# The passage into the third block reordered, and its recurrence's two directions run at an offset

### Which function is being tuned?

```python
x = x + (jax.nn.silu(gat) * val) @ w_down[l]          # end of the second layer (l = 1)

u_lat = modulate(rmsnorm(h_lat, norm_mix_g[l]), m_lat[0], m_lat[1])   # x * (1 + scale) + shift
u_ctx = modulate(rmsnorm(h_ctx, norm_mix_g[l]), m_ctx[0], m_ctx[1])
a_lat, b_lat, gates_lat = jnp.split(u_lat @ w_in, split_at, axis=-1)
a_ctx, b_ctx, gates_ctx = jnp.split(u_ctx @ w_in, split_at, axis=-1)
ob_ctx, state_b = run_b(b_ctx, zeros_b)               # context first, from a zero state
ob_lat, _ = run_b(to_col_major(b_lat, rows), state_b) # then x, its tokens read by column

def rwkv_branch(cols, s0, ...):                       # cols: 1920 columns
    cols = cols + (bidir_shift(cols) - cols) * mu     # mean of both neighbours, mixed in
    r, k, v, w_lo, a_lo, g_lo = jnp.split(cols, ...)  # 3 x 512, then 128 + 128 + 128
    w_log = -softplus(-(w0 + einsum(tanh(w_lo), w2))) - 0.5     # per direction
    iclr = sigmoid(a0 + einsum(a_lo, a2))                       # per direction
    kk = l2norm(heads(k * k_k))
    y, s_fin = rwkv7_scan(both_dirs(r_h), ..., s0)    # S_t = S_{t-1}(diag(w) + a b^T) + v k^T
```

### Which lines change?

- **Context early.** Its load, the three other loads, its norm and its transposes are written into the second layer's feed-forward (`context_rows`, one round after each column pair from the second on). The transposes use bank 7, which that loop leaves free. The states' clearing and the gains go there too.
- **x normalised half by half** after the second layer as after the first.
- **The projections part by part.** The 384 low-rank columns come first, then the keys' 512, then the two others. For each slab the context's two tiles are projected, x's two tiles follow, and the shift of that part is written behind them. No `settle` stands between: each step waits for the marks of what it reads. The stream of slabs is in the new order.
- **The last two slabs beside the first preparation.** After the keys' part come tanh, sigmoid and the key sums; projections of the other two slabs and their shifts (`other_products`) then alternate with the rounds of `prep_unit(0, d)`. The store of uT is no longer waited for by every engine, only by ScalarE before it writes over uT.
- **The recurrence.** The two directions run through all four units without meeting; direction 1 begins with eight empty rounds. A chain waits in its place for its preparation, a preparation for the unit two before.

In the diff the removed step-by-step passage is cut, as are unchanged lines:

```diff
-    out += [KD * 512] * 3 + [KD * 384]
+    out += [KD * 384] + [KD * 512] * 3
...
+                    if l == 1 and i == 1:
+                        context = context_rows(p)
+                    if l == 1 and i >= 1:
+                        next(context, None)
...
-                    if l + 1 < DEPTH:
-                        normed[m] = row_norm(m, added)
+                    normed[m] = row_norm(m, added)
                 for b in range(4):
                     bank_free[b] = ("dve", c.dve)
             c.bank = 207
-            for b in range(8):
-                bank_free[b] = None
...
+            def context_rows(mark):
+                if SP:
+                    SP.wait_ge(done[mark[0]], mark[1])
+                    SP.dma_start(ctx_sb, ctx_in.rearrange("b (m p) d -> p (b m) d", p=P)).then_inc(ctx_full, 16)
+                    SP.dma_start(kc2[:, 0:K2A["all"]], k2[:, 0:K2A["all"]]).then_inc(block2_full, 16)
+                    SP.dma_start(lora_sb, lora[:, 0:3 * 512].rearrange("p (a b) -> p a b", a=3)).then_inc(block2_full, 16)
+                    SP.dma_start(rw, rows[0:1, roff:roff + nrow].to_broadcast([P, nrow])).then_inc(block2_full, 16)
...
+                m_gain = dve_after(gains, mark)
+                yield
+                yield
+                if ACT:
+                    ACT.wait_ge(ctx_full, 16)
+                if DVE:
+                    DVE.wait_ge(ctx_full, 16)
+                for m in range(TT):
+                    normed_ctx = row_norm(m, mark, src=ctx_sb, dst=ctx_n, at=4)
+                    yield
+                    for e in range(2):
+                        take(7)
...
+                        p = pe_after(turn_part, normed_ctx)
...
+                        ctx_turned.append((out_act if e else out_dve)(7, columns_out, p, m_gain))
+                        yield
...
+            w3, w1 = open_slab(), open_slab(1)
+            for T in range(2):
+                project(T, 3, w3)
+            for m in range(TT):
+                x_turned += turn_rows_to(uT, xn[:, m, :], m, False, None, normed[m], which=0,
+                                         banks=(4, 5) if m == 0 else (6, 7), at=S)
+            for T in range(2):
+                project(T, 1, w1)
...
+            for T in (2, 3):
+                project(T, 3, w3)
+            close_slab()
+            all_of(shift(3))
+            for T in (2, 3):
+                project(T, 1, w1)
+            close_slab()
+            all_of(shift(1))
...
+            m_keysums = dve_after(key_sums, shifted[1], *cleared)
...
+            def other_products():
+                project(1, 0, w0)
+                yield
+                for T in range(2):
+                    project(T, 2, w2)
+                    yield
+                u_done.append(1)
+                for T in (2, 3):
+                    project(T, 0, w0)
...
+                yield from shift(0)
...
+                yield from shift(2)
...
             def chain_unit(n, d):
+                while (n, d) not in prepared:
+                    yield
...
             def prep_unit(n, d):
+                while n >= 2 and (n - 2, d) not in step_end:
+                    yield
...
+                while n == 0 and not u_done:
+                    yield
+                if n == 0 and ACT:
+                    ACT.wait_ge(spilled, 16)
...
-            together([], [prep_unit(0, d) for d in range(2)])
-            for n in range(4):
-                together([chain_unit(n, d) for d in range(2)],
-                         [prep_unit(n + 1, d) for d in range(2)] if n < 3 else [])
+            together([other_products()], [prep_unit(0, d) for d in range(2)])
+            together([chain([()] * (8 * d), *(chain_unit(n, d) for n in range(4))) for d in range(2)],
+                     [chain(*(prep_unit(n, d) for n in range(1, 4))) for d in range(2)])
```

More of the change, by code:

```diff
@@ L591, in program, with k2a, row @@
             assert get.at <= ARENA, get.at
+            get = Carve(arena)
+            kc2 = get(3240)
+            u_at = get.at
+            uT = get(KD, T2 * P)
+            lora_sb = get(3, 512)
+            gain = get(KD, 2)
+            ybT = get(4, S)
+            keep = get.at
+            bc = get(T2, B_COLS)
+            nrow, roff = ROW["a_log"], 2 * DEPTH * D
+            rw = get(nrow)
+            work_at = get.at
+            uC = get(KD, S)
+            ctx_room = Carve(arena, keep)
+            ctx_sb, ctx_n = ctx_room(TT, D), ctx_room(TT, D)
+            small = Carve(kc2, K2A["all"])
+            states = [small(4, CH) for _ in range(2)]
+            def k2a(name, n=P, at=0):
+                return kc2[:, K2A[name] + at:K2A[name] + at + n]
+            def row(name, n=512, at=0):
+                return rw[:, ROW[name] + at:ROW[name] + at + n]
             hid = z.rearrange("p a b -> p (a b)")[:, 0:FT * S].rearrange("p (a b) -> p a b", a=FT)
@@ L682, in turn_rows_to @@
+            cleared, ctx_turned = [], []
+            def turn_rows_to(dst, src, m, by_act_first, norm_col, *marks, which=None, banks=None, at=0):
+                banks = banks or ((0, 1) if m == 0 else (2, 3))
                 out = []
@@ L1275, in set_gain @@
                 c.dve += 1
-            ctx_sb = get(TT, D)
-            xn = get(TT, D)
-            load(ctx_sb, ctx_in.rearrange("b (m p) d -> p (b m) d", p=P))
-            set_gain(col("mix2", KD), KD)
-            for src, at, which in ((ctx_sb, 0, 1), (x[:, :, :], S, 0)):
-                norm_rows(src, xn, TT)
-                transposes([(lambda m, k=k: xn[:, m, k * P:(k + 1) * P], uT[:, k, at:at + S], P,
-                             gain[:, k, which:which + 1], mod[:, k, which:which + 1]) for k in range(KD)])
@@ new lines, in program, with project, products @@
+            gT = cc[:, 0:TT * P].rearrange("p (a b) -> p a b", a=TT)
+            flat = lambda a: a.rearrange("p a b -> p (a b)")
+            heads = lambda a: a.rearrange("p (h d) -> p h d", d=CH)
+            PARTS = {0: (0, 512), 1: (512, 512), 2: (1024, 512), 3: (1536, 384)}
+            part_mark, x_turned = {}, []
+            def project(T, s, w):
+                at, n = PARTS[s]
+                b = turn(4)
+                take(b)
+                def products():
+                    for k in range(KD):
+                        left = uT[:, k, T * P:(T + 1) * P] if T < 2 else uC[:, k, (T - 2) * P:(T - 1) * P]
+                        last = mm(bank[b][:, 0:n], left, w[:, k * n:k * n + n], start=(k == 0), stop=(k == KD - 1))
+                    return last
+                p = pe_after(products, *(ctx_turned if T < 2 else [m_uC]))
+                o, v = bc[:, T, at:at + n], bank[b][:, 0:n]
+                if b % 2:
+                    part_mark[T, s] = out_act(b, lambda: copy_act(o, v), p)
+                else:
+                    part_mark[T, s] = out_dve(b, lambda: nc.vector.tensor_copy(o, v), p)
@@ new lines, in shift, with products, add_shift @@
+            def shift(s):
+                at, n = PARTS[s]
+                for seq in range(2):
+                    both = []
+                    for i in range(2):
+                        b = turn(4)
+                        both.append(b)
+                        take(b)
+                        def products():
+                            mm(bank[b][:, 0:n], k2a("shift"), bc[:, 2 * seq + i, at:at + n], start=True, stop=False)
+                            return mm(bank[b][:, 0:n], k2a("shift_n" if i == 0 else "shift_p"),
+                                      bc[:, 2 * seq + 1 - i, at:at + n], start=False, stop=True)
+                        p = pe_after(products, part_mark[2 * seq, s], part_mark[2 * seq + 1, s])
+                    for i in range(2):
+                        b, o = both[i], bc[:, 2 * seq + i, at:at + n]
+                        def add_shift():
+                            tmp = tmp_rooms[i][:, 0:n]
+                            link(tt(tmp, bank[b][:, 0:n], row("mu", n, at), ALU.mult))
+                            return tt(o, o, tmp, ALU.add)
+                        shifted[s] = out_dve(b, add_shift, p)
+                    yield
@@ new lines, in by_column @@
+            def by_column():
+                for k in range(KD):
+                    last = nc.vector.tensor_copy(uC[:, k, :].rearrange("p (w r) -> p w r", w=64),
+                                                 uT[:, k, S:2 * S].rearrange("p (r w) -> p w r", w=64))
+                return last
+            m_uC = dve_after(by_column, *x_turned)
+            if SP:
+                for who, n in x_turned + ctx_turned:
+                    SP.wait_ge(done[who], n)
+                SP.dma_start(u_dram, uT).then_inc(spilled, 16)
@@ L2843, in pack @@
     ga, gb = 2064, 2064 + B_COLS
[L2844 removed]
+    st += [blocks(w, ga + n, ga + min(n + 512, B_COLS)) for n in (1536, 512, 0, 1024)]
     st += tiles(w, (4, 5, 6, 7, 0, 1, 2, 3)) + [blocks(w, 1536, 2048)] + tiles(w, (8, 9, 10, 11))
```

242 lines of the change are left out of this document (113 added, 129 removed).

### Where does the old version spend its time?

The page is one execution under the profiler, slowest core; times in us unless marked ns, Lnnn a source line. Parts: engine busy times, 40 slices in busy tenths (PEclk is TensorE's granted clock), DMA queues, the critical chain, the costliest instruction groups (busy, mean ns, idle before and its releaser), DMA issues. The chain is left out here.

```text
span 2373.5 us, 36283 instructions
## 1 busy us (share of the span) xinstructions
PE 2120.6 (89%) x15874; PEld 1300.1 (55%) x15874; DVE 799.4 (34%) x1619; ACT 504.8 (21%) x1024; POOL 100.9 (4%) x103
## 2 busy tenths in 40 slices
PE   6989999998989999992894888889998998699996
PEld 3446578844446578841342677886468843333332
DVE  1574222301564223301005545435454512311112
ACT  2223221201223222201001322322332200211111
POOL 0001000000001000000000100000002100000000
PEclk9999999999999999996896888988998999799998
DMA  6442245433442233433121000010210045198881
GB/s 253 155 177 87 107 177 212 178 124 151 188 177 88 107 142 147 171 126 154 51 100 42 2 3 3 3 47 18 98 38 3 9 176 216 53 377 352 354 350 72
DMA packets 30509, 313.87 MB, mean 132 GB/s; under 512 B 4746, under 2 KB 7186, under 8 KB 9490
## 3 DMA queue, kind: packets, MB, share of 16 engines
q1 hardware_dynamic: 28050, 308.40, 33.1%
q0 software_dynamic: 2304, 3.15, 0.4%
HBM read 330.39 MB, written 3.16 MB: 141 GB/s over the span
## 5 line engine op out<-in xcount | busy, mean ns | idle before, releaser
L1180 PE MATMUL pair<-arena,weight_ring 128*128 128x256 f32 x1408 | 309.8, 383 | 2.9 <-ACT arena L703 2.9
L509 ACT ACTIVATE arena<-pair 128x512 f32<-128x512 f32 (+6 forms) x331 | 176.4, 547 | 594.8 <-PE pair L803 171.1
L803 PE MATMUL pair<-weight_ring,arena 128*128 128x512 f32 (+1 forms) x640 | 277.5, 587 | 19.1 <-issue 11.4
L1180 PEld LDWEIGHTS pair<-arena,weight_ring 128*128 128x128 f32 x1408 | 270.0, 192 | 43.8 <-issue 6.6
L803 PEld LDWEIGHTS pair<-weight_ring,arena 128*128 128x128 f32 x640 | 123.0, 195 | 156.0 <-issue 150.4
L493 PE MATMUL pair<-weight_ring,arena 128*128 128x512 f32 (+2 forms) x416 | 165.9, 561 | 18.6 <-DVE arena L1304 14.9
L1222 PE MATMUL pair<-weight_ring,arena 128*128 128x512 f32 x352 | 151.5, 592 | 3.1 <-DVE arena L1200 3.1
L1200 DVE SCALAR_TENSOR_TENSOR arena<-pair,columns,arena 128x255 f32<-128x255 f32 (+1 forms) x176 | 76.8, 478 | 208.5 <-ACT arena L1191 207.0
L493 PEld LDWEIGHTS pair<-weight_ring,arena 128*128 128x128 f32 x416 | 77.9, 195 | 105.9 <-issue 93.3
L1222 PEld LDWEIGHTS pair<-weight_ring,arena 128*128 128x128 f32 x352 | 66.8, 190 | 86.7 <-issue 83.2
L1464 PEld LDWEIGHTS pair<-arena 64*64 64x64 f32 x3584 | 111.0, 139 | 3.6 <-issue 2.9
(11 more groups left out here) (461 smaller groups left out, 2605.1 us busy)
## 6 DMA issues: line engine op xcount, KB each, us to landing
weight_ring<-stream SPq DMA_DIRECT2D x85, 2048.0 KB, 7.3
weight_ring<-experts_in SPq DMA_DIRECT2D x17, 2048.0 KB, 10.4
arena<-experts_in SPq DMA_DIRECT2D x15, 2048.0 KB, 11.0
arena<-experts_out SPq DMA_DIRECT2D x8, 2048.0 KB, 14.6
weight_ring<-experts_out SPq DMA_DIRECT2D x8, 2048.0 KB, 13.2
weight_ring<-stream SPq DMA_DIRECT2D x4, 1024.0 KB, 4.8
arena<-rows_in SPq DMA_DIRECT2D x1, 3264.0 KB
weight_ring<-stream SPq DMA_DIRECT2D x2, 1152.0 KB, 5.1
```

The lines of the kernel that those rows point to most:

```text
L509: copy_act = lambda dst, src: nc.scalar.activation(dst, src, ACT_F.Copy)
L803: last = mm(bank[b][:, 0:n], hT[:, k, m * P:(m + 1) * P], w[:, k * n:k * n + n], start=(j == 0), stop=(j == KD - 1))
L1180: last = mm(bank[b][:, j * S:(j + 1) * S], w[:, at:at + P], hT[:, k, :], start=(k == 0), stop=(k == KD - 1))
```

### How long did it take before?

| | |
|---|---|
| median of three runs | 2384.78 us (2382.37 to 2387.23) |
| the profiled execution | 2375.27 us, span 2373.5 |
| mean granted TensorE clock | 0.938 of full speed |
| TensorE busy | 2120.6 us (89%) |
| VectorE, ScalarE, GpSimd busy | 799.4, 504.8, 100.9 us |

### Did it help?

Faster: a run takes 3.6% less time than it did.

The changed kernel takes 2299.49 us (2297.18 to 2301.21, 4 runs) against 2384.78: ratio 0.9642, 95% interval 0.9625 to 0.9658. Its profiled execution took 2298.3 us with a span of 2296.5 and a mean clock of 0.959.

The account below looks back on a forecast made before the run. Waits around the passage's ends and TensorE's waits and low clock in the recurrence were taken as the bound: 2375.3 - 84.8 - 22 = 2268.5, by ratio to the median 2278 us; range 2246 to 2310.

Parts of the forecast that it names:

- Passage: From second feed-forward to recurrence: 242.95 us become 158.2, including 4.5 in the feed-forward, so 84.8 saved.
- Rival 3: Passage bound by VectorE's and ScalarE's chain: 17 us of preparation and up to 10 of late slabs show; 2304 us, chance 0.08.
- The gap: Behind the feed-forward: one TensorE wait of 4.2 us, as banks 0 to 3 are freed by the final norm's last VectorE instruction.
- no wait for a slab: Sign that the passage was forecast right: TensorE never waits there for a weight slab to load.
- The feed-forward: Context's norm and turning moved into it: two TensorE waits of about 1.3 us and 1.8 of transposes, 4.5 us together.
- The recurrence: With direction 1 eight rounds behind: 296.75 us become 275, so 22 us saved; bounds 245 and 305.
- What each wait still shows is its duration less the cover: In the recurrence, the other direction's work hides waits; about 6 us a unit remain, 24 in all.
- the low clock: In the recurrence: time lost to TensorE's lower granted clock, some 20 us before, put at 7.
- the floor: In the recurrence: TensorE's countable work, 196 us of 64x64 matmuls and 36 of preparations, 232 in sum.
- the waits and the two ends: In the recurrence: 24 us of uncovered waits, 5 with direction 0 alone at the start, 7 with direction 1 at the end.
- Rival 1: In the recurrence: offset gains nothing, masks wait behind the other direction's copies and GpSimd; 2300 us, chance 0.14.
- The tail: At the recurrence's end: direction 1 runs alone from its corrections on, costing 7 us, no gain there.

Follow-up runs that it names:

- the run without the gap: Banks-free kernel with TensorE waiting for the third block's second weight slab only ahead of the products that read it: 2285.84 us, ratio 0.9594.
- offset 0: Changed kernel without direction 1's eight empty rounds, still no barrier between units: 2287.23 us, ratio 0.9600.
- banks free: Offset 0 kernel with the third block's first projections taking banks 0 to 3 without waiting for the final norm's last VectorE instruction: 2286.67 us, 0.9597.

### Why was the prediction right in the passage and wrong in the recurrence?

- **Passage, right.** Forecast 158.2 us with the share of the feed-forward, measured 152.2 + 4.8 = 157.0: 85.9 saved against 84.8. TensorE is busy 143.8 us, at 0.99, against 142.9 counted and 3 more for slow products; in the run without the gap it is busy 141.99, so that the slow products cost 1.8. The start of the recurrence waits 2.9 us for the last shift (1.6 forecast), the preparation 1.0. Rival 3 (a chain of VectorE and ScalarE, late slabs) did not come: no wait in the feed-forward is put down to a slab.
- **The gap, right in size and half right in cause.** 4.46 us against 4.2, ended by VectorE's scaling as foretold, but "no wait for a slab" was wrong: the slab would have held it 3.96 us anyway.
- **The feed-forward, right in sum.** Forecast were two waits of about 1.3 us and 1.8 us of transposes; the waits were 0.24 and 0.34, and 1.4 of the 4.8 us came before this feed-forward had begun (its first product at 849.06 against 847.66).
- **The recurrence, wrong.** The step that failed is "What each wait still shows is its duration less the cover". The cover was counted for the masks that gain one and not for the levels that lose theirs: the 0.030 of the earlier trace rows holds only because in lock step each direction covers the other's level mask. The levels came to 127.1 us instead of 112.8. The other failing term, in us the larger one, is the low clock. Term by term, with the table: the floor was put at 232, and the work is 227; the waits and the two ends at 36, and the idle time is 47; the low clock at 7, and it is 29. That the floor was not passed is luck: it had been counted 16 too high (before, 251.56 busy at 0.86 are 216), and the 11 that the offset adds to the work nearly filled that. For the same reason the waits and the low clock of before were not 65 us but 81, with 36 of low clock where I had estimated some 20. The low clock stayed because waits above 2 us remained, which were to be gone: 4.0 on the masks, 3.0 in the last unit's stall, 2.9 at the first product and on the exponentials. Behind each of these the granted clock is 0.50 for some us; the longest such stretch, at the start:

```profile
1246.00:1258.00 12.00, 11.03 (x85) 8.33 (x84) 5.43 (x9) 3.11 (x6) 0.00 (x0) 0.50 0.00 1
```

- **Rival 1** gave the right time (2300) and mostly not the reason. The masks did wait less. GpSimd slowed VectorE at four of the eight additions behind the plain masks (L1603 at 1317.24, 1347.62, 1390.34 and 1423.15: 1.25 to 1.42 us), the first:

```profile
1316.68 1.27 POOL L1776 TENSOR_TENSOR arena<-arena 128x512 f32<-128x512 f32 x1 [40.44 <-DVE arena L1762]
1317.24 1.26 DVE L1603 TENSOR_TENSOR arena<-arena 128x512 f32<-128x512 f32 x1
```

The second row's instruction takes 0.69 us alone (at 1246.30). The Trainium skill (SBUF — State Buffer, Who interferes with whom) has the rule; the trace agrees. It decides nothing here: at offset 0 four of the eight are slowed too, to 1.04 to 1.26 us.
- **The tail,** forecast at 7 us above the floor with direction 1 alone, about right: from 1520.9, where direction 0's last outputs begin, to 1537.91 are 17 us, at a clock of 0.70, of which 4.1 are idle and 4.0 low clock. Before, the last 20 us, with both directions together, held 1.1 and 5.0. The tail costs 2 us, a small part of the offset's price.
- **The whole** stayed inside the range because the range had been drawn to take in the case in which the offset gains nothing; the forecast itself needed the 22 us.

### What carries over to other kernels?

Two chains in lock step cover each other's short waits wherever their steps are equal; before setting them apart, price what the long stage loses, not only what the short stage gains. Where a wait has several causes, taking away the one that the profile names shows the next: only a run tells how far behind it stands. The cheap gain lay in two edits, not timed apart: the order of one engine's queue between two products (what the product needs first, the rest behind), and not issuing all loads at once.

### What did the runs show of the hardware?

TensorE can stand still for 3 to 4 us in the middle of a group while data loads fill the DMA engines (3.62 us before, 3.05 in the changed kernel, 3.95 with the banks free). The page counts 127 instruction packets of together 2.08 MB, 16 KB each. The Trainium skill (Runtime: NRT & Kernel Launch, Instruction fetch mechanics) says that instructions are fetched in blocks of 16 KiB, which agrees with that size, and that the cost is mostly hidden. If these stalls are such a fetch, it was not hidden beside the 1.67 MB of loads; that they are one is not shown.

A weight slab issued 3.5 us before its use was late: the three slabs of that stretch took 6.1, 7.2 and 9.0 us to land (banks free).
